# Gate rows, head blocks and a column-grouped router in a hybrid encoder step

## The diff under test

Six parts, all in `trunk`.

1. **Fold.** Before iteration 0, beside project(0), PE transposes w_mq and w_mk, multiplies them with w_if and adds, so that the gates are products of u and v: `wgu` [96, 4, 36], `wgv` [97, 4, 36] with the bias in row 96. Forget gates are columns 0 to 3, input gates columns 32 to 35. w_mq, w_mk and w_if are loaded earlier; the bias and the router weights later, in slot 16 of project(0).
2. **Gates on four rows.** In slot 5, behind kc, eight products with `wgu` and `wgv` as weights and the tokens streaming give the gates as rows, [36, 128] in RB. Log-sigmoid, both scans (running max and cumulative sum) and the subtractions are done on [4, 128]. One exp gives the four rows w_st.
3. **Back to the full width by the row.** w_st is spread over 96 partitions by four products contracting over 4 partitions (slot 9), and `qcT` is scaled there into `uT`. The argument of w comes from eight products contracting over 4 partitions (slot 11), two per head; DVE masks all four heads in one operation. PE waits for that mask before the products kc qc (slot 12).
4. **GLA heads in block layout.** `qkT` holds q of each head in its own 128-row block with zeros in the other head's half; att is two products with 256 columns, and the products with gS2 contract over 128 partitions. The waits between halves go for full tiles; for the sample tile there are more.
5. **Router on four column groups.** Each block of w_router (padded to 32 columns) is the weights, the tokens stream, and four blocks write four groups of 32 partitions; two rounds accumulate. ACT copies the four partial sums, and in slot 1 one product with `fold` adds them.
6. `upper_x` goes; the exclusive count is the inclusive one minus 1.

The core of the diff (indentation shortened):

```diff
-        qkT = sb("qkT", [128, 4, 128])
+        qkT = sb("qkT", [128, 2 + H, 128])
...
+        wif = mw[0:HC, 0, 0:24 * H].rearrange("p (b g) -> p b g", g=2 * H)
+        row_f, row_ln, row_i, row_m = [mw[0:H, r, :] for r in range(H)]
+        row_c, row_w = [mp[0:H, r, :] for r in range(2)]
...
+        if s == 16 and t == 0:
+            sp.wait_ge(S("consts"), 1)
+            with nc.allow_non_contiguous_dma("small vectors"):
+                for dst, src in late_loads:
+                    sp.dma_start(dst, src).then_inc(S("vec_loaded"), 16)
...
+            act.wait_ge(S("parts_ps"), 4 * (t + 1))
+            copy(picked[:, 0:n], MA[:, 0:n]).then_inc(S("parts_ready"), 1)
+        if s == 1:
             act.wait_ge(S("route_ps"), t + 1)
-            A.activation(sm(n, RS, NE), MA[0:n, 0:NE], ACT.Exp, scale=-1.0).then_inc(S("route_exp"), 1)
+            A.activation(sm(n, RS, NE), MA[0:n, 128:128 + NE], ACT.Exp, scale=-1.0).then_inc(S("route_exp"), 1)
...
         if s == 5:
             act.wait_ge(S("kcT_ps"), t + 1)
             A.mul(kcT[:, :, 0:n], h4(RA, HC, n), HC ** -0.5).then_inc(S("kcT_ready"), 1)
-            act.wait_ge(S("kc_ps"), t + 1)
+            act.wait_ge(S("gates_ps"), t + 1)
             A.mul(kc[0:n], RB[0:n, 0:WC].rearrange("p (h d) -> p h d", h=H), HC ** -0.5).then_inc(S("kc_ready"), 1)
+            copy(row_i[:, 0:n], RB[IG:GR, WC:WC + n]).then_inc(S("irow_ready"), 1)
         if s == 6:
             act.wait_ge(S("qkT_ps"), t + 1)
-            copy(qkT[:, :, 0:n], h4(RA, 128, n)).then_inc(S("qkT_ready"), 1)
+            copy(qkT[:, 0:2, 0:n], h4(RA, 128, n)[:, 2:4])
+            for b in (0, 64):
+                last = copy(qkT[b:b + 64, 2 + b // 64:2 + H:2, 0:n], RA[b:b + 64, 0:256].rearrange("p (h n) -> p h n", h=2)[:, :, 0:n])
+            last.then_inc(S("qkT_ready"), 1)
             act.wait_ge(S("ml_nabs"), t + 1)
-            step(A.activation(sm(n, LNT, H), sm(n, LNT, H), ACT.Exp))
-            A.activation(sm(n, LNT, H), sm(n, LNT, H), ACT.Ln, bias=1.0).then_inc(S("ml_ln"), 1)
-        if s == 7:
-            act.wait_ge(S("irow_ps"), t + 1)
-            copy(mi[:, :, 0:n], h4(RB, 128, n)).then_inc(S("irow_ready"), 1)
-        if s == 9:
-            act.wait_ge(S("gla_o_ps"), t + 1)
-            A.activation(gtmp[0:n].rearrange("p a b -> p (a b)"), RA[0:n, 0:WB], ACT.Square).then_inc(S("gla_sq"), 1)
+            step(A.activation(row_ln[:, 0:n], row_ln[:, 0:n], ACT.Exp))
+            A.activation(row_ln[:, 0:n], row_ln[:, 0:n], ACT.Ln, bias=1.0).then_inc(S("ml_ln"), 1)
+        if s == 8:
             act.wait_ge(S("fm_ready"), t + 1)
             if t == NPT:
                 act.wait_ge(S("states_loaded"), 16 * N_STATE)
-            for h in range(H):
-                last = A.activation(mi[:, h, 0:n], mw[:, h, 0:n], ACT.Exp, bias=m0t[:, h:h + 1])
-            last.then_inc(S("wst_ready"), 1)
+            A.activation(row_w[:, 0:n], row_c[:, 0:n], ACT.Exp, bias=m0t[:]).then_inc(S("wst_ready"), 1)
...
         if s == 11:
             act.wait_ge(S("cols_ps"), t + 1)
-            act.wait_ge(S("gi_ready"), t + 1)
-            A.activation(sm(n, EM, H), RA[0:n, 4:8], ACT.Exp, scale=-1.0).then_inc(S("mcol_exp"), 1)
+            A.activation(sm(n, EM, H), RA[0:n, 0:H], ACT.Exp, scale=-1.0).then_inc(S("mcol_exp"), 1)
...
         if s == 6:
-            dve.wait_ge(S("gates_ps"), t + 1)
-            step(TT(sm(n, GATES, 8), RB[0:n, 0:8], bif[0:n], ALU.add))
-            step(TS(sm(n, LF, H), sm(n, GATES + H, H), 0.0, None, ALU.min))
-            STT(out=sm(n, LNT, H), in0=sm(n, LF, H), scalar=2.0, in1=sm(n, GATES + H, H), op0=ALU.mult,
+            dve.wait_ge(S("irow_ready"), t + 1)
+            raw_f = RB[0:H, WC:WC + n]
+            step(TS(row_f[:, 0:n], raw_f, 0.0, None, ALU.min))
+            STT(out=row_ln[:, 0:n], in0=row_f[:, 0:n], scalar=2.0, in1=raw_f, op0=ALU.mult,
                 op1=ALU.subtract).then_inc(S("ml_nabs"), 1)
-            dve.wait_ge(S("ml_ln"), t + 1)
-            TT(sm(n, LF, H), sm(n, LF, H), sm(n, LNT, H), ALU.subtract).then_inc(S("lf_ready"), 1)
         if s == 7:
             dve.wait_ge(S("att_ps"), t + 1)
             TT(att[0:n, :, 0:n], h4(RA, n, n), upper[0:n, 0:n].unsqueeze(1).to_broadcast([n, H, n]), ALU.mult).then_inc(S("att_ready"), 1)
+            dve.wait_ge(S("ml_ln"), t + 1)
+            step(TT(row_f[:, 0:n], row_f[:, 0:n], row_ln[:, 0:n], ALU.subtract))
+            V.tensor_tensor_scan(row_m[:, 0:n], row_f[:, 0:n], row_i[:, 0:n], m0[g][:], ALU.add, ALU.max)
+            step(V.tensor_tensor_scan(row_c[:, 0:n], row_f[:, 0:n], row_f[:, 0:n], 0.0, ALU.add, ALU.min))
+            step(TT(row_i[:, 0:n], row_i[:, 0:n], row_c[:, 0:n], ALU.subtract))
+            TT(row_c[:, 0:n], row_c[:, 0:n], row_m[:, 0:n], ALU.subtract).then_inc(S("fm_ready"), 1)
...
-            dve.wait_ge(S("irow_ready"), t + 1)
-            dve.wait_ge(S("lfrow_ps"), t + 1)
-            for h in range(H):
-                ins = V.tensor_tensor_scan(mm[:, h, 0:n], h4(RB, 128, n)[:, h], mi[:, h, 0:n], m0[g][:, h:h + 1], ALU.add, ALU.max)
-            tell(ins, "mm_ready", t + 1)
         if s == 9:
-            dve.wait_ge(S("frow_ps"), t + 1)
-            tell(TT(mw[:, :, 0:n], h4(RB, 128, n), mm[:, :, 0:n], ALU.subtract), "fm_ready", t + 1)
+            dve.wait_ge(S("wst_ready"), t + 1)
+            V.tensor_copy(m0[g][:], row_m[:, n - 1:n])
+            dve.wait_ge(S("wrow_ps"), t + 1)
+            V.tensor_copy(decay[:], h4(RB, HC, n)[:, :, n - 1])
+            TT(uT[:, :, 0:n], qcT[:, :, 0:n], h4(RB, HC, n), ALU.mult).then_inc(S("qs_ready"), 1)
...
         if s == 11:
-            dve.wait_ge(S("cols_ps"), t + 1)
-            tell(TT(sm(n, GI, H), sm(n, GATES, H), RA[0:n, 0:4], ALU.subtract), "gi_ready", t + 1)
-            dve.wait_ge(S("wst_ready"), t + 1)
-            for h in range(H):
-                ins = STT(out=mw[0:n, h, 0:n], in0=mw[0:n, h, 0:n], scalar=sm(n, GI + h), in1=minmask[0:n, 0:n],
-                          op0=ALU.add, op1=ALU.min)
-            ins.then_inc(S("arg_ready"), 1)
+            dve.wait_ge(S("arg_ps"), t + 1)
+            TT(mw[0:n, :, 0:n], h4(RB, n, n), minmask[0:n, 0:n].unsqueeze(1).to_broadcast([n, H, n]), ALU.min).then_inc(S("arg_ready"), 1)
         if s == 12:
             dve.wait_ge(S("qk2_ps"), t + 1)
-            TT(qcT[:, :, 0:n], qcT[:, :, 0:n], mi[0:HC, :, 0:n], ALU.mult).then_inc(S("qs_ready"), 1)
             dve.wait_ge(S("w_ready"), t + 1)
...
+def fold_gates():
+    for s in range(SLOTS_T):
+        if s == FOLD_SLOT:
+            pe.wait_ge(S("fold_loaded"), 48)
+            for h in range(H):
+                tr(RA[0:HC, 128 * h:128 * h + HC], wmq[:, h, :])
+            for h in range(H):
+                last = tr(RB[0:HC, 128 * h:128 * h + HC], wmk[:, h, :])
+            last.then_inc(S("wT_ps"), 1)
+        if s == FOLD_SLOT + 1:
+            pe.wait_ge(S("wT_ready"), 1)
+            for h in range(H):
+                g8 = RA[0:HC, 2 * H * h:2 * H * h + 2 * H]
+                mmul(g8, qcT[:, h, 0:HC], wif[:, h, :], start=True, stop=False)
+                last = mmul(g8, kcT[:, h, 0:HC], wif[:, H + h, :], start=False, stop=True)
+            last.then_inc(S("wg_ps"), 1)
...
-                last = mmul(MA[0:n, 0:NE], yT[:, k, 0:n], wr[:, k, :], start=(k == 0), stop=(k == KD - 1))
-            last.then_inc(S("route_ps"), 1)
+                last = mmul(MA[32 * (k % 4):32 * (k % 4) + 32, 0:n], wr[:, k, :], yT[:, k, 0:n], start=(k < 4), stop=(k >= 4))
+                if k >= 4:
+                    last.then_inc(S("parts_ps"), 1)
+        if s == 1:
+            pe.wait_ge(S("parts_ready"), t + 1)
+            mmul(MA[0:n, 128:128 + NE], picked[:, 0:n], fold[:], start=True, stop=True).then_inc(S("route_ps"), 1)
...
-            last.then_inc(S("kc_ps"), 1)
+            gates_t = RB[0:GR, WC:WC + n]
+            for h in range(H):
+                mmul(gates_t, wgu[:, h, :], uT[:, h, 0:n], start=(h == 0), stop=False)
+            for h in range(H):
+                last = mmul(gates_t, wgv[:, h, :], mp[0:HC + 1, h, 0:n], start=False, stop=(h == H - 1))
+            last.then_inc(S("gates_ps"), 1)
...
-            done("kc_ready")
-            srcs = [qcT, kcT, mp]
-            for b in range(3 * H):
-                last = mmul(RB[0:n, 0:8], srcs[b // H][0:HC, b % H, 0:n], wif[:, b, :], start=(b == 0), stop=(b == 3 * H - 1))
-            last.then_inc(S("gates_ps"), 1)
         if s == 7:
             done("qkT_ready")
-            for h in (0, 2, 1, 3):
-                b = 64 * (h % 2)
-                if h == 1:
-                    step(last)
-                last = mmul(RA[0:n, 128 * h:128 * h + n], qkT[b:b + 64, 2 + h // 2, 0:n], qkT[b:b + 64, h // 2, 0:n], start=True, stop=True)
+            for p in range(2):
+                last = mmul(h4(RA, n, n)[:, 2 * p:2 * p + 2], qkT[:, p, 0:n], qkT[:, 2 + 2 * p:4 + 2 * p, 0:n], start=True, stop=True)
             last.then_inc(S("att_ps"), 1)
...
```

(75 more changed lines are left out.)

66 lines of the change are left out of this document (38 added, 28 removed).

## The computation

```
u  = silu(conv(cc))                        # (T, 4, 96)
qc = u @ w_mq ; kc = u @ w_mk / sqrt(96)   # per head
gates = concat(qc, kc, vc) @ w_if + b_if   # (T, 8): ig | f
lf = log_sigmoid(f); Fc = cumsum(lf); a = Fc + m0
Dm[t,s] = Fc[t] - Fc[s] + ig[s]  (s <= t)
m = max(a, max_s Dm); w = exp(Dm - m); w_st = exp(a - m)
num = (qc kc^T * w) vc + w_st * (qc @ C0)
den = (qc kc^T * w) 1  + w_st * (qc @ n0)
h = num / max(|den|, exp(-m)); C, n, m are carried on
GLA: att = (q e^b)(k e^-b)^T masked ; o = att v + (q e^b) S0
router: s = sigmoid(x @ w_router), x (T, 1024), 16 experts
```

## Baseline

| what | us |
|---|---|
| median of 3 runs | 1380.88 (1375.57 to 1395.33) |
| the profiled execution's own time | 1375.65 |
| its span | 1373.9 |
| PE busy | 1193.0 (87%) |
| DVE busy | 727.6 (53%) |
| ACT, POOL busy | 408.2, 407.9 (30% each) |

### One profiled run, no edit

One profiled execution on the slowest core, in us unless ns is written; L12 is line 12 of the kernel. 1 busy time (PEld: TensorE's weight loads), 2 busy tenths in 40 slices (PEclk: granted clock), 3 DMA queues, 4 the chain that ended last, 5 costly groups with the idle time before them and its releaser, 6 DMA issues. The chain is left out here.

```text
span 1373.9 us, 16707 instructions
## 1 busy us (share of the span) xinstructions
PE 1193.0 (87%) x6141; PEld 800.2 (58%) x6141; DVE 727.6 (53%) x1742; ACT 408.2 (30%) x861; POOL 407.9 (30%) x439
## 2 busy tenths in 40 slices
PE   4899799999999999999999989868973499999960
PEld 2466475575575565575566558545742477877840
DVE  0014222677877789789789979895253000000006
ACT  1152331431531531522432243214211121122116
POOL 7112104405215305405501440121022233233216
PEclk9999899999999999999989957765575699999985
DMA  9975852763654553543435334330001599999935
GB/s 269 325 247 167 307 179 80 243 180 110 208 163 122 189 160 103 177 141 92 159 116 158 100 121 134 112 135 16 16 31 25 137 321 304 315 302 302 297 80 218
DMA packets 151781, 235.63 MB, mean 172 GB/s; under 512 B 22859, under 2 KB 125170, under 8 KB 151570
## 3 DMA queue, kind: packets, MB, share of 16 engines
q1 hardware_dynamic: 139394, 203.09, 46.5%
q0 software_dynamic: 10544, 31.06, 9.2%
q10 hardware_dynamic: 1760, 0.40, 0.1%
HBM read 206.97 MB, written 31.74 MB: 174 GB/s over the span
## 5 line engine op out<-in xcount | busy, mean ns | idle before, releaser
L1249 PE MATMUL bank_pair<-win,xT 128*128 128x384 f32 (+3 forms) x1024 | 389.2, 530 | 13.9 <-DMA win<-in_w_in 12.8
L1249 PEld LDWEIGHTS bank_pair<-win,xT 128*128 128x128 f32 x1024 | 195.0, 198 | 153.9 <-issue 64.2
L947 DVE MAX8 top<-score 128x8 f32<-128x384 f32 (+6 forms) x201 | 175.0, 871 | 4.2
L948 DVE MATCH_REPLACE8 score<-top,score 128x384 f32<-128x384 f32 (+6 forms) x201 | 172.0, 856 | 0.0
L1350 PE MATMUL bank_pair<-w_out,yT 128*128 128x512 f32 x256 | 116.3, 608 | 0.0
L598 POOL TENSOR_TENSOR small<-small,pexp 128x4 f32<-128x4 f32 (+1 forms) x9 | 9.4, 1047 | 339.7 <-DVE small L1137 339.7
L1350 PEld LDWEIGHTS bank_pair<-w_out,yT 128*128 128x128 f32 x256 | 49.2, 196 | 62.4 <-issue 61.2
L1721 DVE TENSOR_TENSOR hT<-gate,bank_pair 128x160 f32<-128x160 f32 x32 | 10.3, 321 | 128.8 <-ACT gate L1679 128.8
L1316 PEld LDWEIGHTS bank_pair<-va,pT 128*128 128x128 f32 (+1 forms) x296 | 48.6, 237 | 30.9 <-ACT pT L655 18.2
L1201 PE MATMUL bank_pair<-ident,lm 128*128 128x128 f32 (+2 forms) x156 | 29.5, 323 | 40.1 <-POOL lm L540 20.2
L1316 PE MATMUL bank_pair<-va,pT 128*128 128x64 f32 (+1 forms) x296 | 52.7, 327 | 13.0 <-ACT pT L655 13.0
(11 more groups left out here) (350 smaller groups left out, 2055.8 us busy)
## 6 DMA issues: line engine op xcount, KB each, us to landing
win<-in_w_in SPq DMA_DIRECT2D x90, 768.0 KB, 4.5
win<-in_w_in SPq DMA_DIRECT2D x18, 1024.0 KB, 5.3
win<-in_w_in SPq DMA_DIRECT2D x18, 840.0 KB, 5.6
win<-in_w_in SPq DMA_DIRECT2D x18, 800.0 KB, 4.4
wg<-in_w_exp_gate SPq DMA_DIRECT2D x12, 1024.0 KB, 17.8
wu<-in_w_exp_up SPq DMA_DIRECT2D x12, 1024.0 KB, 22.6
wd<-in_w_exp_down SPq DMA_DIRECT2D x12, 1024.0 KB, 18.0
x<-in_x_prompt SPq DMA_DIRECT2D x8, 512.0 KB, 7.4
```

Of the source, the lines that this page charges most:

```text
L947: step(V.max(top8[0:n], sc))
L948: step(V.match_replace(sc, top8[0:n], sc, NEG))
L1249: last = mmul(zb[0:n, 0:w], xT[:, kk, 0:n], win[:, i % NWIN, k, 0:w], start=(kk == 0), stop=(kk == KD - 1))
```

## Forecast, written ahead of the run

PE was taken to bound iterations 1 to 6 and 8, DVE iteration 7. Terms -6.6 - 21.5 - 2.65 - 3.2 - 3 + 3.5 = -33.5, clock -4, total -37.5: 1375.65 to 1338 us, range 1312 to 1364.

## On the chip

Change in run time: -4.1%.

| kernel | median us | runs | ratio to before, 95% interval |
|---|---|---|---|
| before, in the same comparison | 1382.45 | 1375.57 to 1395.33 | |
| changed | 1327.30 | 1323.86 to 1331.74 | 0.9592 (0.9515 to 0.967) |

The change takes 55 us off the medians. The two profiled executions are 1375.65 and 1331.74, 43.9 apart: the one of before lies at the low end of its runs, the one of after at the high end.

What follows compares the result with a forecast made beforehand.

Steps and rivals of the forecast that it cites:

- PE's work per tile: PE's products per prompt tile: 11.4 us out, 8.1 in, saving 3.3 per tile.
- router: Router products on PE, from iteration 2 on: 0.83 us against 1.80, saving 1.0 per tile.
- Iteration 7: Iteration bound by DVE: 6.3 us of work out, net -3.2, bounds 0 and -5.
- The waits costed at nothing: Slots 1 and 12: PE's new waits for ACT's copied partial sums and DVE's argument mask, covered by other work; 0 us.
- The wait of iteration 0: PE's wait for DVE ahead of the numerators goes as qcT is scaled earlier: -2.65 us, bounds 0 and -2.65.
- Rival 1: PE's saving not handed on: it waits earlier for DVE or POOL; half the gain left, 1357 us; chance 0.20.
- iteration 8: Sample tile, PE-bound at half clock with 32 tokens: -3 us, bounds 0 and -5.
- Rival 2: Array-shape changes around 4-partition products cost 0.17 us each, 1.4 per tile, 11 in all: 1349; chance 0.10 with router.
- Rival 3: New short products in slots 5, 9, 11 lower the clock: 1418 us, chance 0.05; small form 1378, chance 0.05.
- The start: Fold's 16 transposes or products in project(0) on PE delay iteration 0 by 3.5 us, bounds 0 and 6.
- The clock: Without the eight-column gate trains and one-column products, fewer half-clock stretches on PE: -4 us, bounds 0 and -15.
- The level: Base of the forecast: the profiled run's 1375.65 us taken as undisturbed, 5.2 under the median of three, nothing added.

Runs made afterwards that it cites:

- the late fold loads: Changed kernel with the fold's three loads issued in slots 7 to 9 of the first projection instead of slot 1; 1326.3 us, ratio 0.9587.
- the reordered kernel: Changed kernel with the start's transfers in another order and w_out's 4 MB sent in four parts over iteration 1; 1313.6 us, ratio 0.9493.

## Looking back

### Why the prediction was right, and where it was wrong

**PE's work per tile** was right: 3.3 forecast, 3.6 read; router 1.0 and 1.0. Iterations 2, 3 and 4, where clock and idle hardly changed, are 4.5, 4.0 and 3.7 us shorter for a forecast of 4.3. Iteration 7, forecast by DVE's work, is 2.7 shorter for 3.2.

**The waits costed at nothing** were nothing: in the changed trace PE waits 0.4 us in all for the partial sums, and none of its listed waits is for the argument's mask. The wait of iteration 0 is gone as forecast: PE works 63.78 of its 63.94 us.

**Rival 1** came true in small. In tiles 4, 5 and 6 PE waits 0.44, 0.96 and 2.90 for DVE ahead of the GLA outputs (L1538), where it waited 0.32 and 0.27 in tiles 4 and 6 of before; the total of its idle time stayed. And from iteration 8 on 3 us were to be gained, and 1.6 were lost up to the experts. PE now arrives earlier than DVE:

```profile
887.93 3.78 PE L1344 MATMUL bank_pair<-kT,qT 64*128 64x512 f32 x4 [4.60 <-DVE small L1015]
```

4.60 of waiting for the second head's maximum where there were 2.08.

**Rival 2** was wrong for 4 partitions: the products over 4 rows cost 0.24 each in a train of eight. The Trainium skill ("TensorEngine Tiling (Array Packing)", Key Properties) says that a change of the tiling mode drains TensorE. The alternation of 128 and 64 partitions agrees, 0.17 more per product; at 4 partitions no run here shows such a price, though a train of like products enters the form only once.

**Rival 3** was right in kind and small: behind the argument's products stretches at the lower clock begin in one tile of seven in the changed trace, in four with the late fold loads. They last 3 to 4 us and cost 2 each. Whether the w_st products, ahead of the GLA outputs, have a part in the stretches there stays open.

**The start** came true as a number, 3.6 over all traces for 3.5 forecast (5.3 in the profiled pair, by scatter), but not as it was made up: the fold's 16 products cost 2.0 on PE, and the cause of the rest is open.

**The clock** is the step that was mis-sized, 4 forecast, and its reason was wrong. PE's busy time over iterations 0 to 6 fell from 693.9 to 649.4 us, 44.5, of which work is 3.6 x 7 + 1.0 x 5 = 30. Of the other 14 the clock accounts for about 10, by the sums above (33 and 23); 4 stay open. The surplus lies in iterations 0, 1, 5 and 6. It was laid to the gate trains; the runs show no effect of those on the time, and 10 to 12 us for the old form of the GLA outputs, which the prediction had priced by its gaps only. Undoing the scores with the outputs, the router alone, or all but the mLSTM part also changed the medians by more than the work; how much of that is clock was not separated.

**The level.** That the profiled execution of before was its undisturbed level was a poor choice: the four comparisons give before medians of 1382.45 to 1385.6. The forecast of 1338 came as near as it did by luck in part: a base 7 to 10 us too low and a saving 18 too short, 37.5 against 55, partly cancel. (The low end of the range is added up 2 us too low: 1338 - 24 is 1314.)

### What to carry to other kernels

Price a train of matmuls from start to start, and then by what the clock makes of it: one form of eight products cost 9 us by its gaps and 10 to 12 more that go with a lower clock. Test such a cause by adding the same PE time in another form, and believe the medians over what follows one train in one trace. Before you explain 2 us at one place of a trace, look how far that place scatters over traces of kernels that share its code.

### What the runs showed of the hardware

Streaming 8 or 96 columns against the same weights took the same time, 2.60 and 2.65 us for 12 products. A scan of 128 steps cost DVE 472 ns on 4 partitions and 463 on 128. Three transfers of under 150 KB held SP for 1.7 to 2.9 us each when issued in the first 12 us, and 0.5 to 0.8 when issued from 25 us on in the reordered kernel.
